# A two-layer trunk with top-2-of-8 experts on one core: the first round's gather by matmuls, one block's transposes moved, and other engines for three steps

## What was changed

Routing and round 0: `pick`, a 0/1 matrix that picks the round's tokens, is made on VectorE, and TensorE multiplies the normed x, still in SBUF, by it in fp32 (128 x 128 tiles, 16 matmuls), which gives the round's rows already transposed. The indirect DMA and the transposes of round 0 are left out; those of later rounds stay. The low half of the second expert unit is made by VectorE instead of GpSimd. The steps that prepare row numbers for round 0 come after its tokens are split.

The last block of a round: the transposes of its hidden tile come between the two halves of the preceding down step and not ahead of it.

Norms of layers 1 and 2 (before the dense feed-forward and the odd mixer): the first token block is scaled by ScalarE instead of VectorE. GpSimd's memset of `qT` waits for the normed x of layer 2 and not for the feed-forward's last unit.

```diff
@@ GpSimd
-            pool.wait_ge(multiplied, U_ODD0)
+            pool.wait_ge(xn_ready, 2 * TC * 3)
             pool.memset(qT[:, :, :], 0.0).then_inc(qz_zeroed, 1)
...
             pool.memset(ysb[:, :], 0.0).then_inc(ysb_ready, 2)
-            low_half_of(U_DENSE + 1)
-
-            def fetch_rows(rnd, first=False):
+
+            def fetch_rows(rnd):
 
                 pool.wait_ge(rows_ready, rnd + 1)
...
-            pool.wait_ge(h_saved, 32)
-            fetch_rows(0, True)
             pool.wait_ge(ysb_ready, 2)
@@ TensorE
+            def gather_first():
+
+                pe.wait_ge(place_pick, 2)
+                pe.wait_ge(hg_ready, 2)
+                for b in range(2):
+                    for k in range(4 * b, 4 * b + 4):
+                        for c in range(TC):
+                            last = mm(B[4 + b][:, (k % 4) * P:(k % 4 + 1) * P], xn[:, c, k * P:(k + 1) * P], pick[:, c, :], start=(c == 0), stop=(c == TC - 1))
+                    last.then_inc(turned_ready, 1)
...
+            gather_first()
             slot_rows(0)
-            turn_rows(0)
             pe.wait_ge(route_ready, 1)
...
                     for part in range(2):
+                        if part and j == JB - 2:
+                            transpose_hidden(JB - 1)
                         hi, lo = unit(n + part)
...
                         if j == JB - 1:
                             if not final:
                                 turn_rows(rnd + 1)
-                            transpose_hidden(j)
                         project_down(j - 1, n)
@@ ScalarE, norm()
                 mean_square(layer, 0, residual(layer))
+                if layer:
+                    act.wait_ge(rstd_ready, layer)
+                    for half in range(2):
+                        cols = slice(half * 512, (half + 1) * 512)
+                        A(xn[:, 0, cols], x[:, 0, cols], ACT.Copy, scale=rstd[:, layer, 0:1]).then_inc(xn_ready, 1)
                 mean_square(layer, 1, residual(layer))
@@ VectorE, normalise() and the routing
                     rstd_of(layer, c)
+                    if layer in (1, 2) and c == 0:
+                        continue
                     for half in range(2):
                         cols = slice(half * 512, (half + 1) * 512)
                         V.tensor_scalar(xn[:, c, cols], x[:, c, cols], rstd[:, layer, c:c + 1], None, ALU.mult).then_inc(xn_ready, 1)
...
+            dve.wait_ge(slots_ready, 1)
+            for c in range(TC):
+                V.tensor_scalar(pick[:, c, :], C("slot"), slot_of[:, 0, c:c + 1], None, ALU.is_equal).then_inc(place_pick, 1)
             chain(V.scalar_tensor_tensor(row_of[:, 0:NE, :].rearrange("p r c -> p c r"), second[:, :, :], float(SEQ),
                                          C("tok").unsqueeze(2).broadcast_to([P, TC, NE]), ALU.mult, ALU.add))
-            dve.wait_ge(slots_ready, 1)
             picks(0)
-            rows_out(0, True)
...
-            resume_splits(U_DENSE + 1)
+            split_to(U_DENSE + 2)
...
             packed_out(0)
+            rows_out(0, True)
```

## The program it belongs to

```python
def rms_norm(x, g):
    xf = x.astype(jnp.float32)
    y = xf * lax.rsqrt(jnp.mean(xf * xf, axis=-1, keepdims=True) + EPS)
    return (y * g.astype(jnp.float32)).astype(x.dtype)

def swiglu(x, w_gate, w_up, w_down):
    return (jax.nn.silu(x @ w_gate) * (x @ w_up)) @ w_down

def moe_swiglu(h, router, w_gate, w_up, w_down):
    t = h.reshape(b * s, d)
    logits = (t @ router).astype(jnp.float32)
    top_val, top_idx = lax.top_k(logits, TOP_K)
    top_w = jax.nn.softmax(top_val, axis=-1)
    gates = jnp.sum(jax.nn.one_hot(top_idx, N_EXPERTS, dtype=jnp.float32) * top_w[..., None], axis=1)
    out = jnp.zeros((b * s, d), jnp.float32)
    for e in range(N_EXPERTS):
        out = out + gates[:, e:e + 1] * swiglu(t, w_gate[e], w_up[e], w_down[e]).astype(jnp.float32)
    return out

def reference(x, ...):
    x = x + even_mixer(rms_norm(x, ev_norm_mix), ...)
    x = x + swiglu(rms_norm(x, ev_norm_ffn), ev_ffn_w_gate, ev_ffn_w_up, ev_ffn_w_down)
    x = x + odd_mixer(rms_norm(x, od_norm_mix), ...)
    x = x + moe_swiglu(rms_norm(x, od_norm_ffn), od_router, od_moe_w_gate, od_moe_w_up, od_moe_w_down)
    return rms_norm(x, final_norm)
```

## Baseline

| | before |
|---|---|
| time of the profiled execution | 1418.79 us |
| its span in the profile | 1416.9 us |
| mean granted TensorE clock | 0.978 |
| TensorE matmuls, busy | 1346.1 us, 95% |
| VectorE, busy | 1096.9 us, 77% |
| ScalarE, busy | 915.2 us, 65% |
| GpSimd, busy | 108.2 us, 8% |
| share of TensorE in the chain that ended last | 89% |
| share of VectorE, ScalarE and DMA in that chain | 4%, 3%, 1% |

### Its profile

One profiled execution on the slowest core, in us unless ns is written; L12 is line 12 of the kernel. 1 busy time (PEld: TensorE's weight loads), 2 busy tenths in 40 slices (PEclk: granted clock), 3 DMA queues, 4 the chain that ended last, 5 costly groups with the idle time before them and its releaser, 6 DMA issues.

```text
span 1416.9 us, 18515 instructions
## 1 busy us (share of the span) xinstructions
PE 1346.1 (95%) x6798; PEld 1140.7 (81%) x6798; DVE 1096.9 (77%) x846; ACT 915.2 (65%) x802; POOL 108.2 (8%) x99
## 2 busy tenths in 40 slices
PE   7889999989967999999999999999999999999996
PEld 7679899979866887887888788788878878878884
DVE  5754544467565988988888888888889889888887
ACT  6453333454544777777777777777777777777774
POOL 0210200010136200000000000000000000000000
PEclk9999999989977999999999999999999999999998
DMA  9326655544077999999999999999999999999992
GB/s 359 102 90 200 217 185 179 183 145 149 23 290 252 380 388 353 387 386 378 359 378 386 350 386 385 347 388 379 382 354 379 386 348 388 385 378 359 362 377 93
DMA packets 194458, 431.85 MB, mean 305 GB/s; under 512 B 6896, under 2 KB 38768, under 8 KB 194288
## 3 DMA queue, kind: packets, MB, share of 16 engines
q1 hardware_dynamic: 191248, 419.74, 80.8%
q0 software_dynamic: 3168, 11.54, 2.1%
HBM read 422.86 MB, written 8.39 MB: 304 GB/s over the span
## 4 chain that ended last, share of the span: by engine, by line
PE 89%; DVE 4%; ACT 3%; issue 2%; DMA 1%; POOL 1%; SPq 0%; DVEq 0%; ACTq 0%; POOLq 0%
PE bank L623 28%; PE bank L625 28%; PE bank L624 28%; PE bank L912 2%; PE bank L704 1%; DVE dw_lo L1196 1%; DMA xrow<-h_rows,xrow_at 1%; DVE xn L1222 1%; ACT dw_hi L974 1%; POOL win L505 1%; DMA raw<-in_ev_w_in 0%; ACT xn L986 0%; PE bank L838 0%; ACT S L1015 0%; DVE hid L1496 0%
## 5 line engine op out<-in xcount | busy, mean ns | idle before, releaser
L1491 DVE TENSOR_TENSOR wlo<-raw,whi 128x2048 fp32r<-128x2048 f32 x286 | 653.8, 2291 | 111.8 <-ACT whi L1141 110.9
L1141 ACT ACTIVATE whi<-raw 128x2048 fp32r<-128x2048 f32 x286 | 547.8, 1918 | 163.3 <-PE bank L625 163.3
L623 PE MATMUL bank<-whi,xe_hi 128*128 128x512 f32 x896 | 354.9, 396 | 0.6 <-DVE xe_lo L1462 0.6
L625 PE MATMUL bank<-whi,xe_lo 128*128 128x512 f32 x896 | 350.2, 391 | 0.0
L624 PE MATMUL bank<-wlo,xe_hi 128*128 128x512 f32 x896 | 349.4, 390 | 0.0
L1196 DVE TENSOR_TENSOR dw_lo<-raw,dw_hi 128x2048 fp32r<-128x2048 f32 (+1 forms) x53 | 125.3, 2366 | 112.8 <-ACT dw_hi L974 112.7
L623 PEld LDWEIGHTS bank<-whi,xe_hi 128*128 128x128 f32 x896 | 168.6, 188 | 37.1 <-DVE wlo L1491 2.8
L625 PEld LDWEIGHTS bank<-whi,xe_lo 128*128 128x128 f32 x896 | 168.4, 188 | 36.0
L624 PEld LDWEIGHTS bank<-wlo,xe_hi 128*128 128x128 f32 x896 | 168.8, 188 | 33.8
L623 PE MATMUL bank<-whi,ht_hi 128*128 128x512 f32 x448 | 176.4, 394 | 0.0
L624 PE MATMUL bank<-wlo,ht_hi 128*128 128x512 f32 x448 | 175.2, 391 | 0.0
(11 more groups left out here) (249 smaller groups left out, 1303.2 us busy)
## 6 DMA issues: line engine op xcount, KB each, us to landing
raw<-in_od_moe_w_up SPq DMA_DIRECT2D x104, 1024.0 KB, 5.8
raw<-in_od_moe_w_down SPq DMA_DIRECT2D x96, 1024.0 KB, 5.6
raw<-in_od_moe_w_gate SPq DMA_DIRECT2D x88, 1024.0 KB, 5.5
raw_more<-in_od_moe_w_gate SPq DMA_DIRECT2D x24, 1024.0 KB, 5.5
raw_more<-in_od_moe_w_down SPq DMA_DIRECT2D x16, 1024.0 KB, 6.1
raw<-in_ev_ffn_w_gate SPq DMA_DIRECT2D x11, 1024.0 KB, 5.2
raw<-in_ev_ffn_w_up SPq DMA_DIRECT2D x11, 1024.0 KB, 5.2
raw<-in_ev_ffn_w_down SPq DMA_DIRECT2D x11, 1024.0 KB, 4.7
```

The lines of the kernel that those rows point to most:

```text
L623: mm(out, a[0], b[0], start=first, stop=False)
L625: return mm(out, a[1], b[0], start=False, stop=last)
L1141: A(whi[:, n % SPLIT, :], raw_of(U_DENSE + n), ACT.Copy).then_inc(hi_ready, 1)
L1491: V.tensor_tensor(wlo[:, n % SPLIT, :], raw_of(U_DENSE + n), whi[:, n % SPLIT, :].bitcast(F32), ALU.subtract).then_inc(lo_ready, 1)
```

## Forecast, written ahead of the run

TensorE was taken to bound the kernel (busy 95% of the span), so only its waits and slow stretches could be won back. 11.6 + 9 + 4.5 = 25 us off 1420.25 gave 1395.5 us, range 1390.5 to 1403.

## On the chip

The kernel now needs 2.2% less time.

| | before | after |
|---|---|---|
| median time | 1420.43 us (4 runs) | 1388.61 us (1387.49 to 1390.56, 4 runs) |
| ratio | | 0.9781, 95% interval 0.9769 to 0.9792 |
| profiled execution | 1418.79 us | 1390.56 us |
| its span | 1416.9 us | 1388.7 us |
| mean granted TensorE clock | 0.978 | 0.984 (the other three runs 0.986 to 0.987) |

The two profiled spans differ by only 28.2 us: the profiled execution after is the longest of its four, and the one before lies 1.6 us under its median.

A forecast was written before the change was run, and what follows sets the result against it.

The forecast's parts named there:

- its price at 11.6 us: Expert rounds: moving the last block's transposes behind the first half down step removes eight TensorE waits, -11.6 us.
- the 0.5 us a round that the forecast put at risk: Expert rounds: hidden tile's halves have one half step less to be split before the last down step; up to 0.5 us.
- the forecast's terms (25.1): Whole kernel: 11.6 us from the expert rounds, 9 from routing and 4.5 from the norms, given as 25 us off.
- the forecast had 9: Routing: 8 us instead of 14.6 from picks to first expert matmul, with 2.3 from the comparison: -9 us.
- the router's price: Routing: the gather's 16 fp32 matmuls, 32 passes, priced by the router's row, 6.64 us for 32.
- it forecast 8 us: Routing, picks to first expert matmul: 0.5 us of picks, 16 fp32 matmuls, 1.2 us copy and subtraction; 8 instead of 14.6.
- the comparison's 2.3 us: Routing: the comparison ranking experts takes 2.59 us beside GpSimd's split, similar ones 0.3; taking the split away gives -2.3 us.
- about as late: Routing: during the gather VectorE does two splits of 2.3 us and small steps, ending about as late.
- forecast at 4.5 us: Norms before dense feed-forward and odd mixer: ScalarE's multiplications take about 1.2 us beside the addition; -1.4 and -3.1, together -4.5 us.
- rounds that lose part of their gain: Expert rounds: the range's allowance for each round losing part of its gain, up to 0.5 us a round at risk.
- a dearer gather: Routing: the range's allowance for a somewhat dearer gather; no separate size given.
- a low half that came 3 us late in each of eight rounds: Expert rounds: hidden tile's low half, behind VectorE's splits, over 3 us late each round: 1427 us or more; slower 0.02.

## Afterwards

### Why the prediction was too cautious

**The main cause of the gain is the move of the last block's transposes, about 12 of 31 us.** With this part alone put back the changed kernel took 1400.7 us instead of 1388.2. Before, TensorE reached the transposes of the hidden tile straight after the last projection and stood still until VectorE had made the tile. With half a down step ahead of them the tile is there. The forecast had the mechanism right and its price at 11.6 us, the sum of the eight waits that the profile lists. In a round that is a little small. The rounds are 119.07 us apart with the part and 120.56 without it, 1.49 us each, while the listed wait is 1.34: it starts only at the modelled end of the last matmul. Seven times 1.49 and 2.4 us in the last round (1390.91 - 1388.31 from matmul to transpose, less the usual 0.23) would make 12.8 us. Not all of it arrives: from the last row transposes to the end, where 3.9 of these us lie, the kernels with the part are 2.4 to 3.5 us shorter than the one without, so the traces give 11.4 to 12.5 us. The forecast's 11.6 is within that, and within the uncertainty of the time. Of the 0.5 us a round that the forecast put at risk nothing was lost: in the first round the low half of the tile is ready about 0.5 us before the last down step asks for it.

**The step that failed is that each term was taken as the length of a wait or of an interval, and nothing was put down for how fast TensorE runs behind it.** From the norm of layer 1, where the change begins to act, to the end the two profiles differ by 31.0 us, 5.9 more than the forecast's terms (25.1). Of these 5.9 us, 2.1 lie in the stages behind the norms of layers 1 and 2, beyond the two intervals, 1.3 in round 0, 0.7 between the norm of layer 3 and the first expert matmul, and 1.8 from the first row transposes to the end. That the 1.3 us are the clock's is read from the matmuls themselves, and for the 2.1 us it is likely and not shown, as said below. Of the 1.8 us about 1.2 are the 0.15 us by which each of the eight listed waits is too short.

**The gather by matmuls is worth 10.4 us; the forecast had 9.** Alone on the kernel before it gave 1408.9 us against 1419.3. The forecast put the 16 matmuls at the router's price, 6.64 us for 32 passes, and they took 6.54. From the picks to the first expert matmul it forecast 8 us, and it is 7.3. From the first square of the norm before the experts (layer 3) to the first expert matmul the traces differ by 9.66 us (36.05 to 26.39). The largest missing piece is the clock's. Before, TensorE waited 10.9 us for the DMA, and the first matmuls of round 0 came 0.43 us apart, at 1.2 GHz:

```profile
436.95 0.63 PE L624 MATMUL bank<-wlo,xe_hi 128*128 128x512 f32 x1
437.38 0.63 PE L625 MATMUL bank<-whi,xe_lo 128*128 128x512 f32 x1
```

After, it has just run the gather, and from the second one on they come 0.23 us apart:

```profile
423.17 0.39 PE L622 MATMUL bank<-wlo,xe_hi 128*128 128x512 f32 x1
423.40 0.39 PE L623 MATMUL bank<-whi,xe_lo 128*128 128x512 f32 x1
```

From the first expert matmul to the row transposes at the end of the round it is 108.01 us before (436.36 to 544.37) and 106.67 after (422.83 to 529.50). With the 9.66 they make 11.0 us, which the time of the gather alone allows (8.8 to 12.9 by its interval). They had no term in the sum, though a row before showed the slow matmuls: the first expert matmul took 0.80 us, where most take 0.39.

**One step inside this part was wrong: the comparison's 2.3 us as a gain of its own.** That comparison does wait for GpSimd. With the split back on GpSimd it took 2.04 us instead of 0.29, and ended when GpSimd's subtraction ended. The Trainium skill, page "SBUF — State Buffer", section "SBUF: two separate sides", describes the port pair that VectorE and GpSimd share as "an exclusive lock, not a bandwidth split", and counts among those that take it a VectorE operation with two SBUF inputs beside a GpSimd operation that reads SBUF. By that rule the comparison has to wait, and the trace agrees. But the first expert matmul came 26.46 us after the first square of the norm before it with the split on GpSimd and 26.39 us without. The picks came 1.7 us earlier without, and this was lost again: the earlier gather ran almost wholly at 1.2 GHz (6.54 us against 5.21), and the split, which someone has to make, stood on VectorE ahead of the tokens' low half, for which TensorE then waited 0.22 us. The forecast also named VectorE's splits as ending "about as late" as the gather, which they do; but the 2.3 was counted for a move that by itself brought nothing measurable (1389.9 against 1388.2 us, intervals overlapping). That the part did not fall short of 9 us is luck. With the split left on GpSimd the stretch is already 9.6 us shorter than before (36.05 to 26.46), so the forecast had 2.3 us too much for the comparison and 3 us too little for the gather (6.6).

**The norms were forecast at 4.5 us and gave 5 to 7.** The intervals came out to a tenth as forecast: 4.51 to 3.14 us in layer 1 and 6.24 to 3.13 in layer 2, together 4.48. The kernel time moved more: 6.8 us with this part alone added to the kernel before (5.1 to 8.9 by the interval), 5.9 us with it alone taken from the changed kernel, which is too uncertain to tell from 4.5. What failed is that the shorter interval was taken as all of the gain. From the norm of layer 1 to that of layer 3 three kernels without the part take 309.8 (before), 307.9 and 310.4 us, and four with it 303.2 (the changed kernel), 303.5, 303.5 and 305.8: by the means 5.4 us less, 0.9 more than the intervals. The granted clock would be a reason. Between 284 and 312 us it is 0.82, 0.88 and 0.88 in the three and 0.88, 0.94, 0.94 and 0.94 in the four. The longest of the four also has 0.83 between 145 and 165 us, where the other three have 1.00. But kernels with the same code in these stages so differ by over 2 us, more than this 0.9, and that the clock gives the rest is likely and not settled.

**The range was open on the wrong side.** It allowed for rounds that lose part of their gain and for a dearer gather, both of which would make the time longer, and left 5 us below the middle. Measured alone, all three terms came out above their forecast, by 0.9 (less than its uncertainty), 1.4 and 1.4 to 2.3 us. The three parts add up to 29.7 us (12.5 + 10.4 + 6.8) of the 31.1 us that the change makes by its ratio on 1419.3 us; the 1.4 us left are within what these runs can resolve. Two sums of the forecast were off besides. 1420.25 less 25.1 is 1395.2, not 1395.5. And a low half that came 3 us late in each of eight rounds would cost 24 us, which only cancels the gain; 1427 us would take nearly 4 us a round.

**Why the two profiles show only 28.2 us.** The profiled execution after had a bad stretch ahead of the change's first effect. The windows from 60 to 90 us, in code that is the same in both, follow; the columns are the stretch, its length, busy us (and instructions) of TensorE, its weight loads, VectorE, ScalarE and GpSimd, the granted clock, the DMA share and GB/s. Before:

```profile
60.00:90.00 30.00, 28.79 (x163) 24.64 (x164) 12.86 (x17) 13.73 (x27) 0.93 (x1) 1.00 0.21 67
```

and after:

```profile
60.00:90.00 30.00, 28.97 (x151) 24.56 (x150) 12.09 (x15) 10.89 (x24) 0.00 (x0) 0.89 0.12 37
```

The granted clock is 0.89 instead of 1.00, and the norm of layer 1 begins 2.75 us later (93.23 against 90.48). That run has a mean clock of 0.984; the other three of the changed kernel, 2 to 3 us shorter, have 0.986 to 0.987. By stretches, in us:

| stretch | before | after | less |
|---|---|---|---|
| start to the norm of layer 1 | 90.5 | 93.2 | -2.7 |
| to the norm of layer 3 | 309.8 | 303.2 | 6.6 |
| to the first expert matmul | 36.1 | 26.4 | 9.7 |
| to the row transposes of the first round | 108.0 | 106.7 | 1.3 |
| six rounds more | 723.6 | 714.4 | 9.2 |
| to the end | 149.0 | 144.8 | 4.2 |

Without the first line that is 31.0 us, as the times have it (31.1).

### What to carry to other kernels

Where an engine that bounds the kernel stands still for a partner's result, look for work that needs nothing of that result and put it in between; count the gain of a round from the spacing of the rounds and not from the listed wait, follow it to the end of the kernel, and check in the same trace that the next consumer still gets its input in time. When a wait on TensorE is removed, give the clock a term of its own: look whether the matmuls behind the wait run at 1.2 GHz, and leave room for it on the faster side of the range. When work moves from one engine to another to free a third, follow it to the first instruction on the critical path, as the freed time may go into the moved work.

### What the runs showed of the hardware

- How long TensorE is slow behind an idle stretch differs between executions of the same code. At the norm of layer 2 (284 to 312 us) the granted clock was 0.88 in the changed kernel's profile and 0.94 with only the transposes of the expert rounds put back, which come later. The Trainium skill, page "TensorE: Matmul & The Clock Gate", section "What's actually happening", calls the slow phase at a kernel's start run-variable; these traces show the like in the middle of a kernel. The mean clock does not explain all of the spread. With VectorE scaling the first block again and the memset still late, the fastest of five runs took 1389.99 us (0.985), and the three with 0.981 took 1393.37, 1393.57 and 1397.37 us.
- A GpSimd memset, which reads nothing, holds up VectorE's multiplications from SBUF to SBUF: two took 3.72 us with it behind the split, 1.98 us with the memset later. VectorE's additions that read PSUM were not held up: in the kernel before, two of them took 1.29 us from 290.67 us on, beside a GpSimd subtraction of 4.60 us that began at 290.07, and 1.27 us from 297.00 on, with GpSimd idle.
- At 1.2 GHz the passes of an fp32 matmul come 0.21 us apart for 8 columns (router) as for 128 (gather). At 2.4 GHz those of the gather came 0.11 us apart.
